# First mixer of a two-layer decoder: the state-space scan beside v's projection, z projected ahead of v, the sample states' decays on ScalarE, the gate's bias by two rows

## The diff under test

It concerns the first mixer alone. **Order of the projections:** `z` takes v's place behind `dt`, and `v` takes z's; all twelve Silus of the convolved channels now precede the work on z's tiles on ScalarE, and the step sizes' Exp stands between z's fourth and fifth tile. **Tiles:** the scan's sums, states and turned state leave the rotating four banks for two banks of their own (`side`, banks 4 and 6), with semaphores of their own; the convolved x's transposes (`xtm`) are emptied by VectorE instead of ScalarE; the tail's transposes (`ctl`) move behind the running sums of the decays. **Scan inside v's projection:** `beside_v` puts each `ssd` and the `csb` two steps ahead, the states and the turned state between v's tiles. **v:** ScalarE copies its tiles and applies Gelu in place later; its sum over channels moves into `u`'s projection. **Samples:** GpSimd no longer multiplies; ScalarE does it in eight instructions of 128x128 per sample (`decay_s0`), between its other work; VectorE's samples are spread as 2, 2, 1, 1, 2 around the work on v and the gate, the last two behind the gate. **Gate:** the bias is added by two matmuls of an fp32r high and low row for both halves of a head. **out0:** it starts with the first gated head and waits head by head; the sums of squares move from its fifth to its eighth call. Several semaphores are merged into counters (`mixer_by_vector`, `mixer_by_scalar`), and `bank` is shifted so that the experts' tiles stay in their banks.

```diff
...
-        plan("xbc", CC), plan("dt", 1, "v"), plan("v", 8), plan("tr0", 8), plan("bcT", 1, "v"), plan("cb", 1)
-        plan("z", 8), plan("vmean", 1, "v")
-        plan("csB", 6, "v"), plan("stA", 4, "v"), plan("csC", 2, "v"), plan("sfT", 2)
+        plan("xbc", CC), plan("dt", 1, "v"), plan("z", 8), plan("xtm", 4, "v"), plan("bt", 1), plan("bcT", 1, "v")
+        plan("cb", 1), plan("ctl", 3), plan("v", 8)
...
+        def side(n):
+            return ps[:, 4 + 2 * (n % 2), :]
...
-            return n_of("csB", i) if i < 6 else n_of("csC", i - 6)
+            return SUMS + i if i < 6 else SUMS_6 + i - 6
...
+        weights("z", w0[:, 2048:3072])
         weights("v", w0[:, 1024:2048])
-        weights("z", w0[:, 2048:3072])
...
-            pool.wait_ge(S("exc_ready"), 1)
-            for b in range(NB + 1):
-                if b < NB:
-                    pool.wait_ge(S(f"state_loaded{b % 4}"), 16 * (b // 4 + 1))
-                    g.tensor_tensor(s0[b % 4], s0[b % 4], exc[:, :, b:b + 1].broadcast_to([P, DC, P]), ALU.mult) \
...
+            pool.wait_ge(S("y_ssd_done"), 8)
+            load_s0(2), load_s0(3)
+            pool.wait_ge(S("side_emptied"), TURNS + 2)
...
+            for b in range(1, NB + 1):
+                pool.wait_ge(S("s0_used"), b)
+                g.dma_start(ssm_out[b - 1].rearrange("(c p) n -> p c n", p=P), s0[(b - 1) % 4]) \
+                    .then_inc(S(f"state_stored{(b - 1) % 2}"), 16)
+                if 4 <= b + 2 < NB:
+                    load_s0(b + 2)
...
+                                if arrive is not None and c0 == 0 and i == 0:
+                                    arrive(k0 + k)
...
-            project("v", HT, DC, D)
...
+            project("z", HT, DC, D)
+            pe.wait_ge(S("mixer_by_scalar"), SAMPLE_SCALES)
...
+                    b = take(n_of("xtm", 2 * j + half))
...
-            project("z", HT, DC, D)
...
+            pe.wait_ge(S("mixer_by_vector"), TAIL_COPIED)
+            for i in range(3):
+                b = take(n_of("ctl", i))
...
+            def take_side(n):
+                if n == 1:
+                    pe.wait_ge(S("mixer_by_vector"), DECAY_EXPONENTS)
+                if n >= 2:
+                    pe.wait_ge(S("side_emptied"), n - 1)
+                return side(n)
...
-            csb(0), csb(1)
-            for i in range(4):
-                ssd(i)
-                csb(i + 2)
...
+            v_steps = [0]
+            def beside_v():
+                i = v_steps[0]
+                v_steps[0] += 1
+                if i in (1, 3, 5, 7):
+                    ssd(i // 2)
+                    csb(i // 2 + 2)
+                if i in (8, 9):
+                    states(i - 8)
+                if i == 10:
+                    pe.wait_ge(S("side_emptied"), STATES + 2)
+                    ssd(4)
+                    csb(6)
+                if i == 12:
+                    ssd(5)
+                    csb(7)
+                if i == 13:
+                    ssd(6)
+                if i == 15:
+                    ssd(7)
+                    for half in range(2):
+                        b = take_side(TURNS + half)
+                        for c in range(4):
+                            last = tr(b[:, c * P:(c + 1) * P], sfin[:, (4 * half + c) * P:(4 * half + c + 1) * P], ident)
+                        last.then_inc(S("side_done"), 1)
+            pe.wait_ge(empty["a"], emptied(n_of("cb"))[1])
+            csb(0), csb(1)
+            project("v", HT, DC, D, beside_v)
...
-                if b_ == 0:
-                    pe.wait_ge(empty["v"], emptied(n_of("bcT"))[1])
-                if b_ >= 2:
+                if b_ < 2:
+                    pe.wait_ge(S("side_emptied"), TURNS + 1 + b_)
...
-                if i % 2 == 0 and i // 2 < 6:
-                    spread_bc(i // 2)
-                if i == 8:
+                if i in (0, 1, 4, 7, 11, 14):
+                    spread_bc((0, 1, 4, 7, 11, 14).index(i))
+                if i == 3:
                     pe.wait_ge(S("y_ssd_used"), 8)
+                    pe.wait_ge(S("v_gelu"), DC)
+                    for c in range(DC):
+                        last = mm(ps[:, 7, 0:T], ones, V[:, c, :], start=(c == 0), stop=(c == DC - 1))
+                    last.then_inc(S("mixer_sums"), 1)
+                if i == 9:
...
+                for part in (bs_hi, bs_lo):
+                    mm(split(b[:, 0:TP], 2), onehot_r[32:33, 0, :],
+                       part[:, h * P:(h + 1) * P].unsqueeze(1).broadcast_to([1, 2, P]), start=(part is bs_hi), stop=False)
                 for j in range(2):
-                    mm(b[:, j * P:(j + 1) * P], v_tm[:, j, h * P:(h + 1) * P], wsT[:, h, :], start=True, stop=False)
-                    last = mm(b[:, j * P:(j + 1) * P], ones[32:33, :], bsr[:, h * P:(h + 1) * P], start=False, stop=True)
+                    last = mm(b[:, j * P:(j + 1) * P], v_tm[:, j, h * P:(h + 1) * P], wsT[:, h, :], start=False, stop=(j == 1))
...
-            pe.wait_ge(S("ya_ready"), 1)
...
+            def half_ready(c):
+                if c < DC:
+                    pe.wait_ge(S("ya_ready"), c + 1)
+                else:
+                    pe.wait_ge(S("yb_ready"), c - DC + 1)
...
-                if out_steps[0] == 5:
+                if out_steps[0] == 8:
...
-                if out_steps[0] == 8:
-                    pe.wait_ge(S("yb_ready"), DC)
...
-            for c in range(DC):
-                b = tile(n_of("v", c))
-                f(V[:, c, :], b[:, 0:T], ACT.Gelu_apprx_tanh).then_inc(empty["a"], 1)
...
+            def gate(c):
+                b = tile(n_of("z", c))
+                f(Z[:, c, :], b[:, 0:T], ACT.Silu).then_inc(empty["a"], 1)
+            for c in range(4):
+                gate(c)
+            act.wait_ge(S("mixer_by_vector"), STEP_ABS)
+            f(dtr[3], dtr[3], ACT.Exp, scale=-1.0).then_inc(S("mixer_by_scalar"), 1)
+            act.wait_ge(S("mixer_by_vector"), STEP_SIZES)
+            f(exd[:, 0:8], dtr[1][:, TP:T], ACT.Exp)
+            f(exd[:, 8:16], dtr[0][:, TP:T], ACT.Copy).then_inc(S("mixer_by_scalar"), 1)
+            for c in range(4, DC):
+                gate(c)
...
+            copies("ctl", [conv_o[:, i * 512:(i + 1) * 512] for i in range(3)], lambda b: b[0:11, :])
...
-            for i in range(8):
+            def decay_s0(b_):
+                act.wait_ge(S(f"state_loaded{b_ % 4}"), 16 * (b_ // 4 + 1))
+                for c in range(DC):
+                    last = f(s0[b_ % 4][:, c, :], s0[b_ % 4][:, c, :], ACT.Copy, scale=exc[:, c, b_:b_ + 1])
+                last.then_inc(S("s0_decayed"), 1)
...
+            for i in range(5):
                 lmat(i)
-            copies("sfT", [ssm_o[:, 4 * i:4 * i + 4, :].rearrange("p c n -> p (c n)") for i in range(2)])
+            copies("v", [V[:, c, :] for c in range(4)], lambda b: b[:, 0:T])
+            for i in range(5, 8):
+                lmat(i)
...
+            decay_s0(0), decay_s0(1)
+            for c in range(4, DC):
+                b = tile(n_of("v", c))
+                f(V[:, c, :], b[:, 0:T], ACT.Copy).then_inc(empty["a"], 1)
...
+            act.wait_ge(empty["a"], emptied(n_of("v", 7))[1])
+            for c in range(DC):
+                f(V[:, c, :], V[:, c, :], ACT.Gelu_apprx_tanh).then_inc(S("v_gelu"), 1)
+            decay_s0(2), decay_s0(3)
...
+            def gate_a(c):
+                b = tile(n_of("u", c))
+                f(U[:, c, :], b[:, 0:T], ACT.Gelu_apprx_tanh).then_inc(empty["a"], 1)
...
+            act.wait_ge(S("mixer_by_vector"), V_CENTRED)
             for c in range(DC):
                 f(v_sq[:, c, :], V[:, c, :], ACT.Square).then_inc(S("v_squares"), 1)
-            for c in range(DC):
-                b = tile(n_of("u", c))
-                f(U[:, c, :], b[:, 0:T], ACT.Gelu_apprx_tanh).then_inc(empty["a"], 1)
...
+            for c in range(4):
+                gate_a(c)
...
+            act.wait_ge(S("bs_loaded"), 16)
+            f(bs_hi, bsr, ACT.Copy).then_inc(S("mixer_by_scalar"), 1)
+            decay_s0(4)
...
+            decay_s0(5)
+            for c in range(4, DC):
+                gate_a(c)
+            decay_s0(6)
...
+            decay_s0(7)
...
+            for i in range(4):
+                b = tile(n_of("xtm", i))
+                v.tensor_copy(x_tm[:, i // 2, (i % 2) * 512:(i % 2 + 1) * 512], b).then_inc(empty["v"], 1)
...
+            lmat(0), lmat(1)
             weigh(0)
-            lmat(0), lmat(1)
...
-            for b_ in range(6):
-                sample_state(b_)
...
+            sample_state(0), sample_state(1)
+            dve.wait_ge(S("mixer_sums"), MEAN)
+            for c in range(DC):
+                last = STT(out=V[:, c, :], in0=ps[:, 7, 0:T], scalar=-1.0 / D, in1=V[:, c, :], op0=ALU.mult, op1=ALU.add)
+            last.then_inc(S("mixer_by_vector"), 1)
+            sample_state(2), sample_state(3)
...
+            dve.wait_ge(S("mixer_by_scalar"), BIAS_HI)
```

(15 more changed lines are left out.)

203 lines of the change are left out of this document (82 added, 121 removed).

## What the kernel has to compute

```python
def mixer_even(h, conv0, ssm0, w_in, a_ws, a_bs, a_ln_g, a_ln_b, conv_w, conv_b, dt_bias, a_log, d_skip, b_norm, w_out):
    u, v, z, xbc, dt = jnp.split(h @ w_in, SPLIT0, axis=-1)
    u = jax.nn.gelu(u)
    v = layernorm(jax.nn.gelu(v), a_ln_g, a_ln_b)
    ya = chunk_spatial_gate(u, v, a_ws, a_bs)      # u * (tril(ws) @ v + bs), chunks of 128
    xbc, conv_new = causal_dwconv(xbc, conv0, conv_w, conv_b)
    xs, bm, cm = jnp.split(jax.nn.silu(xbc), [B_INNER, B_INNER + B_GROUPS * B_STATE], axis=-1)
    dtf = jax.nn.softplus(dt + dt_bias)
    y, ssm_new = ssd_scan(xs4, dtf, -jnp.exp(a_log), bm, cm, ssm0)
    y = y + d_skip[:, None] * xs4
    yb = group_rmsnorm(y * jax.nn.silu(z), b_norm, B_GROUPS)
    return jnp.concatenate([ya, yb], axis=-1) @ w_out, conv_new, ssm_new, v
```

## Where the time went without the edit

| | |
|---|---|
| median of 3 runs | 2239.31 us (2233.41 to 2240.7) |
| the profiled execution's own time | 2245.91 us |
| its span, first to last instruction | 2244.2 us |
| granted TensorE clock, mean | 0.946 of 2.4 GHz |
| busy: PE / PEld / DVE / ACT / POOL | 92% / 74% / 64% / 50% / 7% |
| `v` from 87.1 to 114.9 us, `z` from 130.0 to 158.7, scan to 207.0, `u` to 248.3, gate to 291.2, `out0` to 364.8 | |

### Profiler output for the unedited kernel

How to read it: one execution, slowest core, us unless ns; L and a number is a source line. 1 busy time by engine, 2 the same in 40 slices (tenths; PEclk the granted TensorE clock), 3 DMA queues, 4 the chain that set the end, 5 groups by cost and what they waited for, 6 DMA issues and landing times.

```text
span 2244.2 us, 27574 instructions
## 1 busy us (share of the span) xinstructions
PE 2058.1 (92%) x10563; PEld 1666.2 (74%) x10563; DVE 1434.9 (64%) x1638; ACT 1132.6 (50%) x1177; POOL 148.3 (7%) x179
## 2 busy tenths in 40 slices
PE   7887689989999998879889999999999999999995
PEld 6775576646999898646548788888888888888884
DVE  5417823343555654564335888888888888888884
ACT  4132122223444455103123877777777777777773
POOL 2001301010000000330010100000000000000000
PEclk9997789989999998679999999999999999999998
DMA  6331435464687353246553999999999999999992
GB/s 157 106 95 57 145 100 207 168 234 131 226 281 235 112 166 117 84 116 238 186 202 132 370 361 383 373 369 378 370 381 361 386 355 391 366 381 364 395 364 76
DMA packets 184174, 556.60 MB, mean 248 GB/s; under 512 B 12606, under 2 KB 15898, under 8 KB 183686
## 3 DMA queue, kind: packets, MB, share of 16 engines
q1 hardware_dynamic: 165326, 475.96, 58.7%
q0 software_dynamic: 17472, 74.82, 10.2%
q10 hardware_dynamic: 1296, 4.72, 0.5%
HBM read 533.76 MB, written 34.90 MB: 253 GB/s over the span
## 4 chain that ended last, share of the span: by engine, by line
PE 80%; DVE 12%; DMA 3%; ACT 3%; issue 2%; POOL 0%; POOLq 0%; DVEq 0%; ACTq 0%; SPq 0%
PE banks L1330 28%; PE banks L1321 14%; PE banks L740 7%; PE banks L772 6%; PE banks L773 5%; PE banks L774 5%; PE banks L792 4%; PE banks L1109 2%; DMA arena<-in_cache_mem_k 1%; PE banks L822 1%; PE banks L1342 1%; DVE arena L1953 1%; DMA arena<-in_xa_wq 1%; DVE arena L2023 1%; DVE arena L2164 1%
## 5 line engine op out<-in xcount | busy, mean ns | idle before, releaser
L2248 DVE TENSOR_TENSOR expert_parts<-arena,expert_parts 128x2048 fp32r<-128x2048 f32 x224 | 509.2, 2289 | 65.7 <-ACT expert_parts L1666 65.6
L1666 ACT ACTIVATE expert_parts<-arena 128x2048 fp32r<-128x2048 f32 x224 | 428.6, 1917 | 110.0 <-PE banks L1330 89.3
L1330 PE MATMUL banks<-expert_parts,token_parts 128*128 128x512 f32 x1920 | 459.5, 397 | 3.6 <-DVE token_parts L2251 3.6
L1330 PEld LDWEIGHTS banks<-expert_parts,token_parts 128*128 128x128 f32 x1920 | 360.1, 188 | 90.7 <-issue 3.8
L772 PE MATMUL banks<-token_parts,weight_parts 128*128 128x264 f32 x960 | 281.3, 293 | 31.6 <-DVE weight_parts L1723 11.2
L2248 DVE TENSOR_TENSOR weight_parts<-arena,weight_parts 128x2048 fp32r<-128x2048 f32 x112 | 255.8, 2290 | 60.0 <-ACT weight_parts L1666 60.0
L773 PE MATMUL banks<-token_parts,weight_parts 128*128 128x264 f32 x960 | 278.6, 290 | 0.0
L774 PE MATMUL banks<-token_parts,weight_parts 128*128 128x264 f32 x960 | 278.3, 290 | 0.0
L1723 DVE TENSOR_TENSOR weight_parts<-arena,weight_parts 128x1024 fp32r<-128x1024 f32 (+1 forms) x146 | 171.6, 1193 | 139.9 <-ACT weight_parts L1370 126.4
L1666 ACT ACTIVATE weight_parts<-arena 128x2048 fp32r<-128x2048 f32 x112 | 215.0, 1921 | 60.7 <-PE banks L1321 37.8
L1370 ACT ACTIVATE weight_parts<-arena 128x1024 fp32r<-128x1024 f32 (+1 forms) x146 | 150.1, 1035 | 186.0 <-PE banks L774 156.9
(11 more groups left out here) (429 smaller groups left out, 2306.5 us busy)
## 6 DMA issues: line engine op xcount, KB each, us to landing
arena<-in_moe_w_gate SPq DMA_DIRECT2D x112, 1024.0 KB, 7.7
arena<-in_moe_w_up SPq DMA_DIRECT2D x112, 1024.0 KB, 7.3
arena<-in_moe_w_down SPq DMA_DIRECT2D x112, 1024.0 KB, 7.3
arena<-in_ev_w_in SPq DMA_DIRECT2D x36, 512.0 KB, 3.7
arena<-in_cache_mem_k POOLq DMA_DIRECT2D x16, 1024.0 KB, 6.7
arena<-in_cache_mem_v POOLq DMA_DIRECT2D x16, 1024.0 KB, 6.0
arena<-in_od_w_in SPq DMA_DIRECT2D x32, 512.0 KB, 3.8
token_rows<-in_x_prompt POOLq DMA_DIRECT2D x25, 512.0 KB, 5.3
```

What stands on the lines that cost most here:

```text
L1330: last = mm(ps[:, 2 * (kind == "up") + half, :], x, w[:, k * width + half * SL:k * width + (half + 1) * SL], start=(c == 0 and w is hi and ...
L1666: f(parts_of(u)[0], raw_of(u), ACT.Copy).then_inc(S("hi_made"), 1)
L2248: TT(lo, raw_of(u), hi.bitcast(F32), ALU.subtract).then_inc(S("lo_made"), 1)
```

## Forecast, written ahead of the run

TensorE ends every stage of the first mixer, with gaps waiting for ScalarE and VectorE. Savings 4.7 + 26.2 + 1.1 + 25.7 + 1.6 = 59.3 off 2239.3 give 2180.0 us; 8-in-10 range 2167 to 2202.

## Timing with the edit

Run time went down by 2.5%.

The changed kernel takes 2184.2 us (median of 4 runs, 2180.1 to 2185.1) against 2239.9 for the kernel before it on the same chip: a ratio of 0.9754, interval 0.9732 to 0.9776. Forecast was 2180.0. The profiled execution took 2185.1 us, its span is 2183.4.

What follows compares the result with a forecast made beforehand.

Steps and rivals of the forecast that it cites:

- R4: Rival: the gain is absorbed behind the mixer by a load with a fixed time; 2236 us, chance 0.02.
- B: v's projection with the scan inside it: 77.0 us before, 50.8 after with one 1.0 us wait; saves 26.2.
- A: From 114.9 us to the start of the projection that holds the scan: 15.1 us before, 10.4 after; saves 4.7.
- C: u's projection: 41.3 us before, 40.2 after with a 1.7 us wait at u's fifth tile; saves 1.1.
- D: The gate, from u's end to out0's start: 42.9 us before, 17.2 after; saves 25.7.
- E: out0: 73.6 us before, 72.0 after, half of the old half-clock loss (1.4) given back; saves 1.6.
- R1: Rival: the scan still ends last, PE waiting for VectorE at each ssd; 19 us more, 2199 us, chance 0.11.
- six heads of 0.66: Gate: heads 2 to 7 start about 13.3 us behind u's end and take 0.66 us each, then out0 starts.
- the shorter bias: Gate: bias by two fp32r rows shortens a head from 0.83 to about 0.66 us; worth at most 1 us.
- The decays: Sample states' decays on ScalarE, eight 128x128 instructions: 0.29 us each, 2.3 per sample; bounds 1.3 to 3.3.
- R2: Rival: sample states' loads come late, the gate's third head 7 us later; 2187 us, chance 0.08.
- R3: Rival: TensorE stays at 1.2 GHz through projections with side work; 2276 us if all slow, chance 0.04.

Runs made afterwards that it cites:

- e1: The changed kernel with ScalarE's copies of avT (the transposed gate product) ahead of the eighth sample's decay; 2182.6 us.
- f3: The changed kernel with the whole scan run ahead of v's projection instead of inside it, ScalarE's first four copies of v behind the scan's exponentials; 2206.1 us.
- e4: The changed kernel with the first two samples' decays on ScalarE behind the sixth head's exponential instead of the eighth's; 2182.0 us.
- e3: The changed kernel with the decays of the eight sample states back on GpSimd, one instruction each; 2184.7 us.
- f2: e1 plus 14 useless matmuls filling TensorE's waits behind u, gate bias kept as two one-row matmuls a head; 2181.7 us.
- h1: The changed kernel with the moves of e4 and e1 together, gate bias still two one-row matmuls a head; 2182.2 us.
- h3: f1 run again, beside the changed kernel on the same chip; 2172.5 us.
- g2: f1 with VectorE's seventh sample step moved ahead of the gate's eight products; 2176.2 us.
- e2: The changed kernel without the gate's bias: both one-row matmuls of each head left out; 2178.6 us.
- h2: The changed kernel with the edits of e1 and e2 together: avT's copies first, no gate bias; 2171.5 us.
- f1: h1 with the gate's bias added by one fp32 matmul a head over all 128 rows, VectorE's low-part step gone; 2172.7 us.
- h0: The changed kernel itself run again, beside others on the same chip; 2186.8 us.

## Looking back

### Why the prediction was right, point by point

The forecast's mechanism held and its time was 4.2 us under the result. From 114.9 us on it had 59.3 us saved; by the stages it was 52.4, and z ended 1.6 us earlier, which was in no step: 54.0 at the end of `out0`, where the medians differ by 55.7. So nothing was taken back behind the mixer, as the prediction argued against R4. That the time came so near is in part luck: B was 3.0 us shorter than forecast and A, C, D and E together 9.9 longer, and half of the rest came back by z's earlier end (1.6) and by the medians, which differ by 1.7 us more than the profiles do at the end of `out0`. Its stages:

- **A**, forecast 10.4, measured 11.8. The steps were right: in `e1` it is 10.05 us. What the changed kernel's profile has above that is half clock in x's transposes, some 1.7 us, which some executions show and some don't.
- **B**, forecast 50.8, measured 47.8. The one wait, 1.0 us at the second pair of states, came as forecast (1.02). The term that was mis-sized is `ssd`: 0.6 us for the first chunk's eight instructions and 1.1 for the second's, where the prediction took 0.9 and 1.8 from instructions with 128 stationary columns. Those of `ssd` have 64 (128*64 in their rows) and came 0.07 us apart on the average. The kernel before had that price at full clock, 0.66 us for the same eight at 176.68 us; the row that the prediction shows, 1.12 us, ran at a clock of 0.50. `f3` shows the mechanism itself: scan and projection one behind the other take 70 us, as R1's price had it.
- **C**, forecast 40.2, measured 42.2. The 1.7 us at u's fifth tile were 1.01. The 1.66 us at its first tile were left out of the sum, though the prediction named the path (samples 0 and 1 ahead of v's last four copies) and put it into the range; `e4` takes them away. The other 1.0 is work: 39.5 us of it where the forecast had 38.5.
- **D**, forecast 17.2, measured 23.2 to 23.3: the step that failed. Its waits were right. VectorE and load 7 ended where they should, the third head starts 12.2 us behind u's end against 13.3. But "six heads of 0.66" was wrong twice. The 0.83 us from which it started is half a head of the kernel before (two such pairs make one), so at full clock a head is 1.05 us, and six cost 2.3 us more. And the clock fell in them, 1.87 instead of 1.05, another 4.9. So 2.3 + 4.9 - 1.1 = 6.1. The gate still takes 19.6 us less than before. `e3` gives about 3 of them to the decays and `f3` none to the scan's place; that the rest comes from VectorE's new order, four samples ahead of the scaling of v where six were, is argued from the 13.96 us wait that is gone, and no run tested it by itself. The same holds for z ahead of v and the 5.45 us.
- From the same step: the shorter bias was put at 1 us at most, "since PE waits here". Six heads stand behind the last wait, on the path. Against 1.66 us for a head of two halves of 0.83, 1.05 us saves 0.6 at full clock; at the half clock that came with the one-row matmuls a head took 1.87, more than the 1.66 that it replaced.
- **E**, forecast 72.0, measured 72.4. Half of the old loss was to stay, 1.4; `out0`'s first 64 instructions take 16.38 us against 14.41 at full clock, so 2.0.
- **The decays** at 2.3 us a sample: 2.38 and 2.45. That they keep VectorE's adds short is so (1.22 to 1.23), but `e3` puts the whole move at 3 us.

Of the rivals, R1 doesn't show (PE waits once, 1.02 us), nor R2: ScalarE's wait for a load was 2.79 us, and the state loads landed a median 6.2 us from their issue. The stall of GpSimd's loads of which the Trainium skill, page "SBUF — State Buffer", section "SBUF: two separate sides", warns is one beside a VectorE instruction in a mode that uses two ports; the prediction left that condition out, and the 6.2 us are only 0.6 above the 5.6 beside an idle VectorE. R3 was wrong in the place that it feared, v and u, at 1.00, but its mechanism came in the gate, on some 17 us, and not for the reason that the prediction looked at: it asked only how long PE would stand idle.

### What to carry to other kernels

Before a chain of VectorE and ScalarE is shortened, look for a long projection that doesn't depend on it: here the placing alone was worth 22 us, and the decays moved off GpSimd, which keep VectorE's adds short, 3. A matmul of one row that adds a bias is not free because it is short: hold the granted clock of the stretch beside its rows, and try the same sum over full rows. And count what stands behind the last wait of a stage: there the price of every instruction is paid in full.

### What the hardware did that was not expected

TensorE's clock fell from 2.4 to 1.2 GHz while it was at work: in `f2` no wait over 0.66 us stands between u and the fall, in `h1` none over 1.35. It stayed at 2.4 through a wait of 1.95 us in `h3` and 2.90 in `g2`; in `e3` it fell 3.1 us into a wait of 3.31, in `e2` 0.7 us into one of 3.07. The Trainium skill, page "TensorE: Matmul & The Clock Gate", section "HAM oscillation — how this bites in real kernels", puts such falls down to gaps between bursts of matmuls; `e3` agrees, `f2` and `h1` show a fall within the work. The nine profiles with a fall have it 8.3 to 10.2 us behind the end of u, and in `e4` and `h1` only 0.5 and 0.7 us of the heads had run by then. So the waits and narrow matmuls ahead of the heads may have their part in it; what is shown is that uninterrupted heads without one-row matmuls kept the clock (`h2`, `f1`, `h3`) and heads with them never did.

Between `h1` and `h3` the form of the bias changes in two ways: two fp32r matmuls of one row, or one fp32 matmul of 128 rows. For the rows and against the type speaks the kernel before, whose bias is one row in fp32. PE in its order of time, sixth and seventh of 16 half heads:

```profile
272.35 0.48 PE L1009 MATMUL banks<-arena 1*128 1x128 f32 x2
272.77 0.80 PE L1008 MATMUL banks<-arena 128*128 128x128 f32 x2
```

From 262.21 us, where PE's wait of 13.96 us ends, it had worked without a gap, and its half heads went from 0.83 to 1.45 us here all the same. The changed kernel's profile has one more such fall: behind z, twenty matmuls of 16 rows and 16 columns (113.24 to 115.4 us) and then transposes follow each other without a wait, and the granted clock goes from 1.00 (115 to 116 us) to 0.53 (116 to 117). The same kernel in `h0` keeps 1.00 there, so this one is not in every execution. What about a matmul of few rows brings the clock down, these runs don't tell.

GpSimd's multiplication of a state slows VectorE's add beside it up to three times over (3.71 us against 1.23), but in `e3` only three of eight adds met one.
